# Decay exponents of a chunked scan: from TensorE matmuls to a DRAM broadcast and VectorE, with seam loads moved

## The diff under test

The running sums of each own pair are copied out of PSUM twice (`sums_out`): with the tokens on the partitions (`acs`) and, transposed, with 16 heads on the partitions (`acsT`). The second goes to a scratch row in DRAM (`acs_out`) and comes back as a broadcast of 2048 floats to all 128 partitions, one frame at a time, into one buffer (`seg_in`). DVE takes the minimum with the column's sum and subtracts it, four heads at a time (`decay_rows`); ScalarE's exponential reads SBUF; the causal mask is multiplied into C B^T (`CBm`) ahead of `weigh`. `decays` and `splits` go. Waits on PSUM banks 5 and 6 are rewritten to match.

At the seams: the first two `hS_in` are issued in the last round of retention; the first projection waits for its weight blocks one by one; one w1 block rather than two is loaded early and seven are loaded late, the seventh and w2 behind the wait for the last transpose of y; the first two `hTC_in` are issued in the last two frames; some buffers move.

```diff
-            def decays(t, q):          # PE, four times a frame
-                for k in range(4):
-                    pe.matmul(bank(b)[:, k * T:(k + 1) * T], lhsT=ind[0:96, h:h + 1].to_broadcast([96, T]), rhs=T3[g % 2][0:96, j * T:(j + 1) * T],
-                pe.matmul(bank(b), lhsT=Tn3[g % 2][0:96, j * T:(j + 1) * T], rhs=ind[0:96, 4 * q:4 * q + 4].unsqueeze(2).to_broadcast([96, 4, T]),
-                pe.matmul(bank(b), lhsT=ident, rhs=maskneg4, start=False, stop=True, skip_group_check=True).then_inc(s("seg"), 1)
...
-                act.activation(out=LT[...], in_=bank(5 + q % 2), func=AF.Exp).then_inc(s("LT"), 1)
+                act.activation(out=LT[...], in_=seg[:, 4 * q:4 * q + 4, :].rearrange("p h l -> p (h l)"), func=AF.Exp).then_inc(s("LT"), 1)
...
+            def acs_out(g):            # SP
+                sp.wait_ge(s("acsT"), g - NPP + 1)
+                sp.dma_start(out=acs_d[g, :].rearrange("(j h l) -> h j l", j=2, h=16), in_=acsT[g % 2][0:16, :, :]).then_inc(s("acs_out"), 16)
+            def seg_in(t):             # SP
+                sp.wait_ge(s("acs_out"), 16 * (g - NPP + 1))
+                if f >= 1:
+                    sp.wait_ge(s("LT"), 4 * f)
+                sp.dma_start(out=seg[:].rearrange("p h l -> p (h l)"), in_=acs_d[g, j * 2048:(j + 1) * 2048].unsqueeze(0).to_broadcast([T, 2048])).then_inc(s("seg_in"), 16)
...
             for f in range(NF):        # SP, own frames
                 if f >= 3:
                     hb_out(f - 3)
                     xo_in(f - 1)
+                if t + 1 < NT:
+                    seg_in(t + 1)
                 if t + 1 < NT and slot(t) == 0:
                     x_transpose_S(t + 1)
                 if f >= 1:
                     ys_transpose(f - 1)
...
+                if slot(t) == 0 and g + 1 < NPAIR:
+                    acs_out(g + 1)
                 if f % 2 == 0 and g + 2 < NPAIR:
                     hS_in(g + 2)
+                if f >= NF - 2 and NF >= 8:
+                    hTC_in(f - NF + 2)
...
+            def decay_rows(t):         # DVE
+                dve.wait_ge(s("seg_in"), 16 * (f + 1))
+                dve.wait_ge(s("acs"), g - NPP + 1)
+                for q in range(4):
+                    a = acs[g % 2][:, 16 * j + 4 * q:16 * j + 4 * q + 4].unsqueeze(2).to_broadcast([T, 4, T])
+                    d = seg[:, 4 * q:4 * q + 4, :]
+                    dve.tensor_tensor(out=d, in0=d, in1=a, op=ALU.min).then_inc(s("seg_min"), 1)
+                    dve.wait_ge(s("seg_min"), 4 * f + q + 1)
+                    dve.tensor_tensor(out=d, in0=d, in1=a, op=ALU.subtract).then_inc(s("seg"), 1)
...
             def weigh(f, half):        # DVE
-                dve.wait_ge(s("cb"), f + 1)
+                if half == 0:
+                    dve.wait_ge(s("cb"), f + 1)
+                    if f >= 1:
+                        dve.wait_ge(s("MT"), 4 * f)
+                    dve.tensor_tensor(out=CBm[:], in0=hd(bank(7), 4), in1=mask.unsqueeze(1).to_broadcast([T, 4, T]), op=ALU.mult).then_inc(s("CBm"), 1)
...
                 if t < NT - 1:         # DVE, end of a frame
                     H_add(NPP + f, (0,))
                     x_step(t + 1)
                     H_add(NPP + f, (1,))
+                    decay_rows(t + 1)
...
             for i in range(6):         # POOL, the last seam
-                pool.dma_start(out=w1hi[:, i, :], in_=w1_d[(2 + i) * T:(3 + i) * T, :]).then_inc(s(f"w1hi_in{i}"), 16)
+                w1_in(i)
             y_rstd(NF - 1)
+            every_other(pool, "ysT", NF - 1)
+            pool.wait_ge(s("wo_ps"), 2 * (NF - 1))
+            w1_in(6)
             for i in range(8):
                 pool.dma_start(out=w2[...], in_=w2_d[...]).then_inc(s(f"wk_w2_in{i}"), 16)
...
                 for kc in range(8):    # PE, project(): the first block of each weight
+                    if t == 0 and i == 0:
+                        pe.wait_ge(s("wR"), {"k": 0, "v": 8}[name] + kc + 1)
```

More of the change, by code:

```diff
@@ L34, in _cst_layout @@
     return lay, off
-CSTB_N = 128 + 512 + 1024 + 1024 + 16
+CSTB_N = 128 + 128 + 1024 + 1024
 def host_constants():
@@ L58, in host_constants @@
     Ls = (np.arange(T)[:, None] > np.arange(T)[None, :]).astype(np.float64)
[L59 to L63, removed]
+    mask = np.where(np.arange(T)[None, :] >= np.arange(T)[:, None], 1.0, 0.0)
+    cstb = np.concatenate([np.eye(T), mask, DT.reshape(T, -1), Gq.reshape(T, -1)], axis=1)
     return dict(U=U, Ls=Ls, kd=kd, sd1=np.exp(lg * T), sd4=np.exp(lg * 4 * T), cstb=cstb.astype(ml_dtypes.bfloat16))
@@ L124, in build_program @@
     yrT_d = nc.dram_tensor("yrT_scr", [NF * T, D], BF16, kind="Internal").ap()
+    acs_d = nc.dram_tensor("acs_scr", [NPAIR, 4096], F32, kind="Internal").ap()
     w1_d = nc.dram_tensor("w1_scr", [D, D_FF], BF16, kind="Internal").ap()
@@ L171, in build_program @@
     wO = ca([T, 16, D], BF16)
-    w1lo = ca([T, 2, D_FF], BF16)
+    w1lo = ca([T, 1, D_FF], BF16)
     A2 = ca.off
+    seg = ca([T, 16, T], F32)
     xo = [ca([T, D], F32) for _ in range(2)]
@@ L187, in build_program @@
     LT = ca([T, 16, T], BF16)
-    T3 = [ca([T, 256], BF16) for _ in range(2)]
-    Tn3 = [ca([T, 256], BF16) for _ in range(2)]
-    r3 = ca([T, 256], F32)
+    acsT = [ca([T, 2, T], F32) for _ in range(2)]
+    CBm = ca([T, 4, T], F32)
     dtp = [ca([T, 64], F32) for _ in range(2)]
-    da3 = [ca([T, 2, 96], F32) for _ in range(2)]
+    da2 = [ca([T, 32], F32) for _ in range(2)]
     dec = [ca([T, 96], F32) for _ in range(2)]
+    acs = [ca([T, 32], F32) for _ in range(2)]
     H = ca([T, D], F32)
@@ L204, in build_program @@
     hTC = [ca([T, 8, 256], BF16) for _ in range(2)]
-    w1hi = ca([T, 6, D_FF], BF16)
+    hTC = [hTC[1], hTC[0]]
+    w1hi = ca([T, 7, D_FF], BF16)
     finw = ca([T, D], F32)
-    dumpc = ca([T, D], BF16)
-    rl = [ca([T, 512], BF16) for _ in range(2)]
     ca = Carve(arena, A0, A0 + 32 * KB)
@@ L212, in build_program @@
     ca = Carve(arena, A2, A1)
+    dumpc = ca([T, D], BF16)
+    rl = [ca([T, 512], BF16) for _ in range(2)]
+    ca = Carve(arena, A2 + 8 * KB, A1)
     h2 = [ca([T, D], F32) for _ in range(2)]
@@ L228, in build_program @@
     ident = cstb[:, 0:128]
[L229 to L232, removed]
+    mask = cstb[:, 128:256]
+    DTt = cstb[:, 256:1280]
+    Gq = cstb[:, 1280:2304]
     nw = C("nw")
@@ L258, in w1 @@
     def w1(kc):
-        return w1lo[:, kc, :] if kc < 2 else w1hi[:, kc - 2, :]
+        return w1lo[:, kc, :] if kc < 1 else w1hi[:, kc - 1, :]
     def pair(t):
@@ L359, in yr_out, with hS_in @@
                 sp.dma_start(out=yrT_d[f * T:(f + 1) * T, :], in_=yT[f % 2][:]).then_inc(s(f"yr_out{f % 2}"), 16)
+            def hS_in(g):
+                if g >= 2:
+                    if g - 2 == NPP - 1:
+                        sp.wait_ge(s("edge_ps"), 1)
+                    if g - 2 < NPP:
+                        sp.wait_ge(s("ring_ps"), ringU(g - 2, 5) + 1)
+                    else:
+                        sp.wait_ge(s("ring_ps"), ringZ(2 * (g - 2), 1) + 1)
+                    sp.wait_ge(s("dt_ps"), g - 1)
+                else:
+                    sp.wait_ge(s("xn"), NT)
+                every_other(sp, "hn_out", g)
+                sp.dma_start(out=hS[g % 2].rearrange("p k t -> p (k t)"), in_=hnT_d[g * T:(g + 1) * T, :]).then_inc(s(f"hS_in{g % 2}"), 16)
             x_in(0)
@@ L373, in _ @@
                     x_in(t + 4)
+                if t == NT - 1:
+                    hS_in(0)
+                    hS_in(1)
                 if t - 1 >= NP:
@@ L387, in _ @@
                     x_transpose(t + 3)
[L389 to L403, removed]
             def x_transpose_S(t):
@@ L470, in hTC_in @@
                 else:
-                    sp.wait_ge(s("y_own_ps"), 2 * NF)
+                    sp.wait_ge(s("ring_ps"), ringZ(NT - 3 + 2 * p, 1) + 1)
                 for j in range(2):
@@ L503, in _ @@
             ho_out(NF - 2)
-            hTC_in(0)
             hb_out(NF - 2)
@@ L507, in _ @@
             hb_out(NF - 1)
-            hTC_in(1)
+            if NF < 8:
+                hTC_in(0)
+                hTC_in(1)
             for k in range(2):
@@ L571, in _ @@
             for kc in range(8):
-                wr_part(kc, 1024, "wk_in")
+                wr_part(kc, 1024, f"wk_w2_in{kc}")
             pool.wait_ge(s("cst_in"), 16)
@@ L576, in _ @@
             for kc in range(8):
-                wr_part(kc, 2048, "wv_in")
+                wr_part(kc, 2048, f"wv_w1_in{kc}")
             NL = 32
@@ L634, in w_mid @@
                     pool.dma_start(out=wO[:, i, :], in_=w_out[i * T:(i + 1) * T, :]).then_inc(s("wO_in"), 16)
-                elif i < 20:
+                elif i < 18:
                     kc, c = (i - 16) // 2, (i % 2) * 2048
@@ L644, in _ @@
             pool.memset(halo[:], 0.0).then_inc(s("halo0"), 1)
-            for k in range(2):
-                pool.memset(da3[k][:], 0.0).then_inc(s("da0"), 1)
             pool.memset(H[:], 0.0).then_inc(s("H0"), 1)
```

(101 more changed lines are left out.)

29 lines of the change are left out of this document (10 added, 19 removed).

## What the kernel has to compute

```python
dt = softplus(dt_raw + dt_bias) * valid           # per step and head (16 heads, 4 groups)
a_cs = cumsum(dt * a, axis=2)                     # running sums inside a chunk
xdt = xs * dt[..., None]
seg = a_cs[:, :, :, None] - a_cs[:, :, None, :]
lmat = exp(where(causal, seg, -inf))
cb = einsum('bclgn,bcsgn->bclsg', cm, bm)
y_diag = einsum('bclsgr,bcsgrp->bclgrp', cb[..., None] * lmat, xdt)
# y = y_diag + (C from the carried state) * exp(a_cs) + xs * d_skip, gated and normalised
h = h + concat([y_ret, y_ssd]) @ w_out
h = h + square(relu(rmsnorm(h) @ w_ff1)) @ w_ff2  # then a last rmsnorm
```

## Where the time went without the edit

| | |
|---|---|
| time, three executions | 2972.19, 3154.63, 3417.96 us (median 3154.63) |
| the profiled execution: time, span of its slowest core | 2975.15 us, 2973.5 us |
| busy share of the span: PE, DVE, ACT, POOL | 94%, 42%, 42%, 38% |
| chain of work that ended last: PE, DMA, DVE | 86%, 5%, 3% |
| HBM read, written | 189.44 MB, 82.31 MB |

### One profiled run, no edit

One profiled execution on the slowest core, in us unless ns is written; L12 is line 12 of the kernel. 1 busy time (PEld: TensorE's weight loads), 2 busy tenths in 40 slices (PEclk: granted clock), 3 DMA queues, 4 the chain that ended last, 5 costly groups with the idle time before them and its releaser, 6 DMA issues.

```text
span 2973.5 us, 60904 instructions; the slowest of 8 cores (2956.8 to 2973.5 us)
## 1 busy us (share of the span) xinstructions
PE 2784.1 (94%) x20189; PEld 1832.3 (62%) x20416; DVE 1248.2 (42%) x2081; ACT 1238.9 (42%) x2273; POOL 1133.1 (38%) x1464
## 2 busy tenths in 40 slices
PE   4999999999969899999999999994999999999998
PEld 2444444555557778766677776662766766766765
DVE  4334677667635455544444444452222212212221
ACT  2344333443346666666666666661212212212211
POOL 4877778888823222444443444432000000000000
PEclk9999999999989999999999999997999999999999
DMA  8966666667535543445544554439111111211110
GB/s 154 204 165 160 134 126 136 151 140 148 115 69 99 102 87 72 90 111 122 121 109 113 118 122 113 118 86 297 37 37 51 57 41 49 54 43 48 53 43 22
DMA packets 402719, 306.11 MB, mean 103 GB/s; under 512 B 333168, under 2 KB 341488, under 8 KB 401136
## 3 DMA queue, kind: packets, MB, share of 16 engines
q1 hardware_dynamic: 385104, 251.82, 34.0%
q0 software_dynamic: 17312, 50.37, 9.8%
HBM read 189.44 MB, written 82.31 MB: 91 GB/s over the span
## 4 chain that ended last, share of the span: by engine, by line
PE 86%; DMA 5%; DVE 3%; issue 2%; ACT 2%; SPq 1%; POOL 1%; DVEq 0%; POOLq 0%; ACTq 0%
PE ps L812 20%; PE ps L1174 15%; PE ps L1188 15%; PE ps L900 11%; PE ps L1032 7%; PE ps L923 6%; PE ps L910 4%; DMA arena<-aux 2%; PE ps L969 1%; PE ps L971 1%; PE ps L852 1%; DMA arena<-w_in 1%; DMA arena<-arena 1%; DMA arena<-hb_scr 1%; SPq L476 1%
## 5 line engine op out<-in xcount | busy, mean ns | idle before, releaser
L812 PE MATMUL ps<-arena 128*128 128x512 bf16 x3019 | 688.4, 382 | 45.9 <-DVE arena L1437 23.4
L812 PEld LDWEIGHTS ps<-arena 128*128 128x128 bf16 x3104 | 300.2, 98 | 393.8 <-issue 58.6
L1174 PE MATMUL ps<-arena 128*128 128x256 bf16 x4096 | 452.3, 273 | 13.0 <-DMA arena<-hb_scr 13.0
L1188 PE MATMUL ps<-arena 128*128 128x512 bf16 x2000 | 439.5, 379 | 2.5
L1174 PEld LDWEIGHTS ps<-arena 128*128 128x128 bf16 x4096 | 402.0, 98 | 64.3 <-issue 13.5
L900 PE MATMUL ps<-arena 128*128 128x256 bf16 x3680 | 440.3, 274 | 0.9
L560 POOL TENSOR_SCALAR st<-st 128x1 f32<-128x1 f32 (+2 forms) x193 | 45.7, 237 | 997.6 <-ACT arena L1419 874.2
L900 PEld LDWEIGHTS ps<-arena 128*128 128x128 bf16 x3680 | 358.5, 98 | 52.4
L1427 ACT ACTIVATE arena<-ps 128x512 bf16<-128x512 f32 x256 | 152.8, 597 | 477.3 <-PE ps L1174 475.6
L1188 PEld LDWEIGHTS ps<-arena 128*128 128x128 bf16 x2048 | 200.4, 98 | 238.2
L585 POOL TENSOR_TENSOR arena<-arena 128x512 bf16<-128x512 f32 x194 | 245.7, 1278 | 123.7 <-DVE arena L1466 122.7
(11 more groups left out here) (130 smaller groups left out, 3549.6 us busy)
## 6 DMA issues: line engine op xcount, KB each, us to landing
arena<-xin SPq DMA_DIRECT2D x97, 512.0 KB, 6.0
hnT_scr<-arena SPq DMA_DIRECT2D x33, 512.0 KB, 4.6
arena<-hnT_scr SPq DMA_DIRECT2D x33, 512.0 KB, 3.7
hm_scr<-arena SPq DMA_DIRECT2D x32, 512.0 KB, 4.0
arena<-hm_scr SPq DMA_DIRECT2D x32, 512.0 KB, 5.3
out<-arena SPq DMA_DIRECT2D x32, 512.0 KB, 2.9
w_scr<-w_ff POOLq DMA_DIRECT2D x56, 256.0 KB, 5.5
arena<-w_scr POOLq DMA_DIRECT2D x14, 1024.0 KB, 25.2
```

The source lines that it names most:

```text
L812: last = pe.matmul(bank(n % 3), lhsT=hnT[pair(t) % 2][:, kc, j:j + T], rhs=wR[:, kc, c0:c0 + 512], start=(kc == 0), stop=(kc == 7))
L1174: last = pe.matmul(bank(k % 4)[:, j * 256:(j + 1) * 256], lhsT=w1(kc)[:, c0:c0 + T], rhs=hTC[p % 2][:, kc, :], start=(kc == 0), stop=(kc = ...
L1188: last = pe.matmul(bank(4 + 2 * j + nb), lhsT=uT[:, fc, j * T:(j + 1) * T], rhs=w2[:, fc, nb * 512:(nb + 1) * 512], start=(fc == 0), stop= ...
```

## On the chip

New time over old: 1.0358, so slower.

The change made the kernel slower: 1.0358 times the time before, 95% interval 1.031 to 1.0405.

What follows compares the result with a forecast made beforehand. TensorE was taken to bound the own-frame loop; 2975 us less 72 for removed matmuls, 18 at the seams and 5 at the start gave about 2880 us, range 2820 to 3070.

Steps and rivals of the forecast that it cites:

- TensorE bounds the own-frame loop: Own-frame loop: TensorE is the limit, busy 397.54 of 400 us, against DVE 180.38 and ScalarE 250.13.
- the removed matmuls are worth 86 us: Own-frame loop: the streams of `decays` cost about 0.67 us a group, 2.7 a frame, 86 over 32 frames on TensorE.
- DVE needs 16.5 us in a frame: Own-frame loop: added operations at 0.69 us each bring DVE from 11.3 to some 16.5 us in a frame of 22.4.
- should fit: Own-frame loop: DVE's added work fits in the frame, with some waits at its in-order queue.
- 72 of the 86 us stay: Own-frame loop: of the 86 us of removed matmuls, 72 are kept as gain after some waits at DVE's queue.
- The way to the other side: Own-frame loop: each frame waits on the one-buffer chain, growing to 28 us, kernel about 3050; slower at all had chance 0.11.
- the seams give back 23 us: Waits before the last output projections and feed-forward give back 18 us, block-by-block weight waits at the start 5.

## Review

### Why the prediction was wrong

**Main cause.** The change gives DVE eight operations in a frame, four minima and four subtractions, that read both operands from SBUF, and such an operation stands still while GpSimd runs one of its long operations (128x1024, 1.9 us). The minimum took 1.05 us on average and the subtraction 1.25, where undisturbed ones take 0.68 and 0.69: over 128 of each, 118 us, all of it in 60 operations that ended 0.54 to 0.56 us behind the end of such a GpSimd operation. They stand ahead of the sum that frees a PSUM bank for TensorE's next projection, so TensorE waited 112.3 us in 28 waits for that sum. With one operand in PSUM, and the same operations in the same place, none took more than 0.69 us, that wait was 26.3 us, and the kernel took 2932.32 us, 0.988 of the time before, where the changed kernel takes 1.036.

The Trainium skill, page "SBUF — State Buffer", section "Who interferes with whom", says that a DVE instruction with two SBUF inputs contends with a GpSimd instruction that reads SBUF; the same page's "Summary: rules for kernel authors" says that the second to issue blocks until the first finishes. The traces agree: one minimum started 0.32 us behind a GpSimd operation of 1.90 us and took 2.13 us; with an operand in PSUM, over the same GpSimd operation, it took 0.69. The longest subtraction, 3.36 us, fits the order only in part: it began 0.89 us ahead of the recorded start of the GpSimd operation behind which it ended.

**TensorE's clock came on top.** In the loop it was granted 0.90 on average, against 1.00 before. TensorE paused 2.3 to 6.7 us at a time for the sum in 28 of the 32 frames, and the matmuls right behind a pause ran at up to twice their time (16 in 3.57 us at a granted clock of 0.50, against 1.75 us at 1.00). The same 5777 matmuls kept TensorE busy 784.0 us in the changed kernel and 719.5 us at 0.99, in the run without the subtraction: 64.5 us. Against the kernel with the moved loads alone, the loop's difference of 114.5 us is then 72 us less for the matmuls removed (791.3 to 719.5), 64.5 us more for slower ones, and 122 us more of standing still (128.1 against 6.3). That the pauses lowered the clock is read from their order in time; no run changed one without the other. With the exponents moved behind that sum TensorE also stood still, for 75 us of its loop, 52 of it in 40 waits of 1.3 us on average, and was granted 0.98.

**Point by point.**

- That TensorE bounds the own-frame loop: right. It was idle for 11.4 of 797.5 us before; its idle time then grew by 116.7 us and the loop by 114.6.
- That the removed matmuls are worth 86 us: the mechanism was right, the size is 72.
- That DVE needs 16.5 us in a frame, with the added operations at 0.69 us each: this step failed. The 0.69 us was read from an operation with one operand in PSUM. Added are operations with both in SBUF, and with the stalls the eight take 9.2 us in a frame rather than 5.5, and all of DVE's work 20.6 rather than 16.5; with one operand in PSUM it is 16.8. The row's operands (one named `ps`) told that it was of another form. And the kernel before held an operation of the added form, the product of inputs and step sizes (shortest, median and longest in ns below): 29 of its 32 took 1.92 us or more, and each of these ended 1.08 us behind the end of a GpSimd operation; the other three took 1.23. So the trace of before already showed what such an operation pays beside GpSimd.

```profile
L1615 DVE TENSOR_TENSOR arena<-arena x32: 1225/1928/2221, 1198.6 to 1991.4; 128x1024 bf16<-128x1024 bf16 x32
```

- That DVE "should fit" since its load is below the frame's length: half right. DVE was busy 640 of 912 us and not full, but what counted was when its queue reached one operation that TensorE needs.
- That 72 of the 86 us stay: the loop got 114.6 us longer, from 797.5 to 912.1. Without the stalls, with one operand in PSUM, it took 760.6, some 37 us less than before; TensorE still stood still for some 40 us there. So the 72 were too many even at the price of 0.69 us.
- The way to the other side, a chain of exponent, broadcast, DVE and exponential on one buffer, at 28 us a frame and 3050 us: that the time came near is chance, the chain is another. DVE waited for the broadcast once, 5.1 us, ahead of the loop, where TensorE stood still for 10.0 us, a cost that the prediction does not name; and the same chain with one operand in PSUM gave 2932.32 us.
- That the seams give back 23 us: the moved loads alone gave some 16. In the changed kernel the last seam, from the loop's last matmul to the feed-forward's first, went from 58.9 to 43.2 us. At the start the first projection came 7.7 us earlier, and retention ended 2.7 us earlier.

### What to carry to other kernels

A DVE operation's price from a trace holds for its form: in these runs an operation with both operands in SBUF was held up by GpSimd and one with an operand in PSUM was not. So look at what GpSimd does in the place where the operation will stand, look in the trace for an operation of the same form, and where both engines are busy put one operand in PSUM. Ask of work added to an engine with room what stands behind it in that engine's queue and who waits for that. And a pause of TensorE in each frame is paid twice where the clock falls behind it.

### What the runs showed of the hardware

- With both operands in SBUF a 128x512 float32 operation of DVE took from 0.68 to 3.36 us; with one in PSUM all 256 of a loop took 0.68 to 0.69. Beside a 128x1 operation of GpSimd the first kind took 0.68 to 0.69 as well.
- The longest, 3.36 us, began 0.31 us into GpSimd's issue of two DMAs (1.18 us), 0.89 us ahead of the recorded start of GpSimd's next long operation, and ended 0.56 us behind that operation. The issue alone held nothing up: with the subtraction left out, 26 minima began 0.13 us into the same issue, 0.99 to 1.07 us ahead of that operation, and took 0.68 us. Of the 26 subtractions that began 0.82 to 0.89 us ahead of it 25 took 3.29 to 3.36; why these were held up is open.
- A 1 MB broadcast of one 8 KB row of DRAM to 128 partitions took 4.7 to 7.8 us from issue to landing, median 5.6, beside all other traffic.
